# Sample attention scores in eight array tiles at once, keys laid out by quarter, and the third gather issued behind the second

### What is the reference?

```python
def masked_softmax(s, mask):
    s = jnp.where(mask, s.astype(jnp.float32), NEG)
    m = jnp.max(s, axis=-1, keepdims=True)
    e = jnp.exp(s - m) * mask
    return e / jnp.maximum(jnp.sum(e, axis=-1, keepdims=True), 1e-30)
...
def local_attend(q, pos, idx, valid, kv_g, kw, kw_pos):
    T = q.shape[0]
    n_key = N_SEL * L_SEL
    ks = kv_g[..., 0, :].reshape(T, KV_HEADS, n_key, HEAD_DIM)
    vs = kv_g[..., 1, :].reshape(T, KV_HEADS, n_key, HEAD_DIM)
...
    s = jnp.einsum('tghd,tgkd->tghk', q, ks) * SCALE
    o_sel = jnp.einsum('tghk,tgkd->tghd', masked_softmax(s, m_sel).astype(vs.dtype), vs)
...
    s = jnp.einsum('tghd,kgd->tghk', q, kw[:, 0]) * SCALE
    o_win = jnp.einsum('tghk,kgd->tghd', masked_softmax(s, m_win).astype(kw.dtype), kw[:, 1])
    return o_sel, o_win
...
    o = g[..., 0:1] * o_cmp + g[..., 1:2] * o_sel + g[..., 2:3] * o_win
```

### Which lines change?

Keys are no longer split in two halves but in two octets (`o`) of four chunks (`c`). Each score matmul takes 64 array rows (one kv group), 32 columns (the group's 32 queries) and 512 keys, and eight of them, four chunks by two groups, go to eight tiles of the array; group 0 writes bank 0 and group 1 bank 1. A group of scores is followed by one semaphore in place of two, the next group waits until both banks are saved, and the order of TensorE's work is changed. Six buffers hold turned keys in place of four. Rows of the scores now carry a key quarter and a query, the columns carry the kv group; so maxima and sums are folded over four row groups instead of two, separately for the two kv groups, and the mixing is done in two column parts. The selection mask is twice as wide and is copied by ScalarE in two steps. The gather of sample 2 is issued only when that of sample 1 has landed.

```diff
-    row, half = p % NS, p // NS
+    row, quarter = p % 32, p // 32
     rt2 = row % 8
-    tok = np.arange(P)[None, None, :] * 4 + 2 * half[:, None, None] + np.arange(2)[None, :, None]
-    put("win_mask", np.where(tok > rt2[:, None, None], 0.0, NEG))
+    tok = np.arange(P)[None, :] * 4 + quarter[:, None]
+    put("win_mask", np.where(tok > rt2[:, None], 0.0, NEG))
...
-        kT_cur = [rq(4 * P) for _ in range(4)]
+        KSLOTS = 6
+        kT_cur = [rq(4 * P) for _ in range(KSLOTS)]
...
                     act.wait_ge(blocks_picked, 1)
+                    nc.scalar.activation(sel_mask[32:NS], sel_mask[0:32], ACT.Copy).then_inc(mask_spread, 1)
+                if m == 2:
+                    act.wait_ge(mask_spread, 1)
                     nc.scalar.activation(sel_mask[NS:P], sel_mask[0:NS], ACT.Copy).then_inc(mask_spread, 1)
...
-            nc.vector.tensor_scalar(
-                sel_mask[0:NS, :, 2:P - 2].rearrange("p b (n c) -> p b n c", c=2),
-                cand[2][0:NS, :, 0:NCAND].unsqueeze(3).broadcast_to([NS, SB, NCAND, 2]), -0.5, NEG, ALU.is_ge, ALU.mult).then_inc(blocks_picked, 1)
+            for g in range(G):
+                ins = nc.vector.tensor_scalar(
+                    sel_mask[0:32, :, g * P + 2:(g + 1) * P - 2].rearrange("p b (n c) -> p b n c", c=2),
+                    cand[2][g * 32:(g + 1) * 32, :, 0:NCAND].unsqueeze(3).broadcast_to([32, SB, NCAND, 2]), -0.5, NEG, ALU.is_ge, ALU.mult)
+            ins.then_inc(blocks_picked, 1)
...
             load(1)
+            pool.wait_ge(sel_loaded[1], 32)
             load(2)
             for b in range(3, SB):
...
-            def scores(b, q):
-
-                n = 5 * b + q
-                if n >= 2:
-                    pe.wait_ge(chunk_saved, n - 1)
-                B = bank(n % 2)
-                if q < NPAIR:
-                    pe.wait_ge(kT_ready, 9 * b + 2 * q + 2)
-                    for h in range(2):
-                        ins = pe.matmul(B[h * NS:(h + 1) * NS, :], q_bd[:, b, :], kT_cur[(2 * q + h) % 4], start=True, stop=True)
-                else:
-                    pe.wait_ge(kT_ready, 9 * b + 9)
-                    for h in range(2):
-                        pe.matmul(B[h * NS:(h + 1) * NS, 0:WIN // 2], q_bd[:, b, :], kT_cur[0][:, h * WIN // 2:(h + 1) * WIN // 2], start=True, stop=True)
-                    for h in range(2):
-                        ins = pe.matmul(B[h * NS:(h + 1) * NS, WIN // 2:WIN // 2 + NS], q_bd[:, b, :], kT_new[:, h, :], start=True, stop=True)
+            def scores(b, o):
+
+                n = 3 * b + o
+                if n:
+                    pe.wait_ge(chunk_saved, n)
+                pe.wait_ge(kT_ready, 9 * b + (4, 8, 9)[o])
+                for c in range(4):
+                    for g in range(G):
+                        r, q = slice(g * HD, (g + 1) * HD), q_bd[g * HD:(g + 1) * HD, b, g * 32:(g + 1) * 32]
+                        B = bank(g)[c * 32:(c + 1) * 32, :]
+                        if o < 2:
+                            ins = pe.matmul(B, q, kT_cur[(9 * b + 4 * o + c) % KSLOTS][r, :], start=True, stop=True)
+                        else:
+                            ins = pe.matmul(B[:, 0:P], q, kT_cur[(9 * b + 8) % KSLOTS][r, c * P:(c + 1) * P], start=True, stop=True)
+                if o == 2:
+                    for c in range(2):
+                        for g in range(G):
+                            r, q = slice(g * HD, (g + 1) * HD), q_bd[g * HD:(g + 1) * HD, b, g * 32:(g + 1) * 32]
+                            ins = pe.matmul(bank(g)[c * 32:(c + 1) * 32, P:P + NS], q, kT_new[r, c, :], start=True, stop=True)
                 ins.then_inc(chunk_done, 1)
...
+                    for g in range(G):
+                        ins = pe.transpose(B[0:NS, 2 * P + (g + 1) * NS:2 * P + (g + 2) * NS], src[0:NS, NEW_AT + g * NS:NEW_AT + (g + 1) * NS],
+                                           ident[0:NS, 0:NS])
                 ins.then_inc(pt_done, 1)
-
-            O = [[bank(6)[h * NS + g * 32:h * NS + (g + 1) * 32, :] for g in range(G)] for h in range(2)]
 
...
+                    o, g = divmod(q, G)
                     for k in range(4):
-                        for h in range(2):
-                            for g in range(G):
-                                ins = pe.matmul(O[h][g][:, 0:HD], weights[:, k, h * NS + g * 32:h * NS + (g + 1) * 32],
-                                                raw_sel[b % 3][:, 16 * h + 4 * q + k, of(g)], start=(q + k == 0), stop=(h == 1 and q + k == 6))
+                        for c in range(4):
+                            ins = pe.matmul(O[c][:, g * HD:(g + 1) * HD], weights[:, k, c * 32:(c + 1) * 32],
+                                            raw_sel[b % 3][:, 16 * o + 4 * c + k, of(g)], start=(q + k == 0), stop=(o == 1 and k == 3),
+                                            skip_group_check=True)
                     ins.then_inc(values_done, 1)
...
             for b in range(SB):
                 for i in range(4):
                     turn_k(b, i)
-                scores(b, 0)
                 if b:
                     turn_p(b - 1, 0)
-                for q in (1, 2):
-                    turn_k(b, 2 * q + 2)
-                    turn_k(b, 2 * q + 3)
-                    scores(b, q)
-                    if b:
-                        turn_p(b - 1, q)
-                        values(b - 1, q - 1)
-                    if q == 1 and b >= 2:
-                        turn_out(b - 2)
+                scores(b, 0)
+                turn_k(b, 4)
+                turn_k(b, 5)
+                if b:
+                    turn_p(b - 1, 1)
+                    values(b - 1, 0)
+                if b >= 2:
+                    turn_out(b - 2)
+                turn_k(b, 6)
+                turn_k(b, 7)
+                if b:
+                    turn_p(b - 1, 2)
+                    values(b - 1, 1)
+                scores(b, 1)
                 turn_k(b, 8)
-                for q in (3, 4):
-                    scores(b, q)
-                    if b:
-                        turn_p(b - 1, q)
-                        values(b - 1, q - 1)
                 if b:
+                    turn_p(b - 1, 3)
+                    values(b - 1, 2)
+                scores(b, 2)
+                if b:
+                    turn_p(b - 1, 4)
+                    values(b - 1, 3)
                     values(b - 1, 4)
             turn_out(SB - 2)
...
 
-                freed = 5 * b if i < 4 else 5 * b + (3 if i == 8 else (i - 4) // 2 + 1)
-                if freed:
-                    act.wait_ge(chunk_done, freed)
-                copy(kT_cur[i % 4], bank(4 + n % 2)).then_inc(kT_ready, 1)
+                if n >= KSLOTS:
+                    before, j = divmod(n - KSLOTS, 9)
+                    act.wait_ge(chunk_done, 3 * before + j // 4 + 1)
+                copy(kT_cur[n % KSLOTS], bank(4 + n % 2)).then_inc(kT_ready, 1)
...
 
                 dve.wait_ge(o_turned, b + 1)
-                for h in range(2):
-                    ins = nc.vector.tensor_copy(mixT[h * HD:(h + 1) * HD, 0:4, SEQ + b * ST:SEQ + (b + 1) * ST],
-                                                bank(7)[0:HD, h * 32:(h + 1) * 32].rearrange("p (k t) -> p k t", k=4))
-                ins.then_inc(sample_saved, 1)
-
...
-            def masked(b, q):
+                nc.vector.tensor_copy(mixT[:, 0:4, SEQ + b * ST:SEQ + (b + 1) * ST],
+                                      bank(7)[:, 0:32].rearrange("p (k t) -> p k t", k=4)).then_inc(sample_saved, 1)
+
+            both = psum[:, 0:G, :]
+
+            def masked(b, o):
 
                 S = s_all[b % 2]
-                if b >= 2 and q == 0:
+                if b >= 2 and o == 0:
                     dve.wait_ge(pt_done, 5 * (b - 1))
-                n = 5 * b + q
+                n = 3 * b + o
                 dve.wait_ge(chunk_done, n + 1)
-                if q < NPAIR:
-                    dst = S[:, q * 512:(q + 1) * 512]
-                    nc.vector.tensor_tensor(dst.rearrange("p (r n) -> p r n", r=4), bank(n % 2).rearrange("p (r n) -> p r n", r=4),
-                                            sel_mask[:, b, :].unsqueeze(1).broadcast_to([P, 4, P]), ALU.add).then_inc(chunk_saved, 1)
+                if o < 2:
+                    dst = S[:, o * G * 512:(o + 1) * G * 512]
...
                     return
-                win, new = S[:, WIN_AT:WIN_AT + WIN // 2], S[:, NEW_AT:NEW_AT + NS]
-                mask = const("new_mask").rearrange("p (b n) -> p b n", b=SB)[:, b, :]
-                step(nc.vector.tensor_tensor(win, bank(n % 2)[:, 0:WIN // 2], const("win_mask"), ALU.add))
-                nc.vector.tensor_tensor(new, bank(n % 2)[:, WIN // 2:WIN // 2 + NS], mask, ALU.add).then_inc(chunk_saved, 1)
+                win, new = (x.rearrange("p (g n) -> p g n", g=G) for x in (S[:, WIN_AT:NEW_AT], S[0:NS, NEW_AT:S_W]))
+                mask = const("new_mask").rearrange("p (b n) -> p b n", b=SB)[0:NS, b, :]
```

(119 more changed lines are left out.)

56 lines of the change are left out of this document (20 added, 36 removed).

### What does the profiler show before the change?

One profiled execution on the slowest core, in us unless ns is written; L12 is line 12 of the kernel. 1 busy time (PEld: TensorE's weight loads), 2 busy tenths in 40 slices (PEclk: granted clock), 3 DMA queues, 4 the chain that ended last, 5 costly groups with the idle time before them and its releaser, 6 DMA issues.

```text
span 1473.9 us, 29400 instructions
## 1 busy us (share of the span) xinstructions
PE 1373.1 (93%) x11340; PEld 932.1 (63%) x11340; DVE 932.9 (63%) x1592; ACT 668.5 (45%) x1499; POOL 604.8 (41%) x554
## 2 busy tenths in 40 slices
PE   7999997887999869997998999999999999999996
PEld 4545553544444436564444888888888888888885
DVE  5787886785778736666478566666666665333333
ACT  6433325655667636664444444444444444321122
POOL 3234434794677621101474344433344431360523
PEclk9999997978999999998999999999999999999998
DMA  9357556000000075774332123333222227996733
GB/s 369 134 193 253 193 179 224 17 1 1 1 1 1 2 288 231 286 262 116 107 115 87 42 75 87 87 87 87 81 69 66 73 83 187 303 260 193 210 141 122
DMA packets 142712, 195.82 MB, mean 133 GB/s; under 512 B 5163, under 2 KB 121359, under 8 KB 139975
## 3 DMA queue, kind: packets, MB, share of 16 engines
q1 hardware_dynamic: 131039, 127.36, 28.4%
q0 software_dynamic: 11520, 67.11, 12.2%
q10 hardware_dynamic: 56, 0.01, 0.0%
HBM read 168.12 MB, written 30.75 MB: 135 GB/s over the span
## 4 chain that ended last, share of the span: by engine, by line
PE 34%; DVE 12%; issue 6%; ACT 5%; DMA 4%; POOL 2%; DVEq 1%; SPq 1%; ACTq 0%; POOLq 0%
PE psum L1971 24%; DVE arena L2398 3%; DMA arena<-in_w_gate 2%; DMA arena<-in_cache_kv_sel,sel_idx 2%; PE psum L1948 2%; PE psum L1220 2%; PE psum L1232 2%; DVE arena L2441 2%; ACT arena L2158 1%; DVE arena L2472 1%; PE psum L1258 1%; DVE arena L2447 1%; ACT arena L2212 1%; PE psum L1280 1%; ACT arena L2196 1%
## 5 line engine op out<-in xcount | busy, mean ns | idle before, releaser
L1971 PE MATMUL psum<-arena 128*128 128x272 f16 x5544 | 647.5, 279 | 7.9 <-DVE arena L2392 5.1
L1971 PEld LDWEIGHTS psum<-arena 128*128 128x128 f16 x5544 | 537.4, 97 | 116.6 <-DVE arena L2392 5.4
L2398 DVE SCALAR_TENSOR_TENSOR arena<-arena 128x512 f16<-128x512 f32 x154 | 139.8, 938 | 124.4 <-ACT arena L2158 124.4
L2909 PE MATMUL psum<-arena 128*128 128x512 f16 (+1 forms) x768 | 150.9, 354 | 0.0
L1130 POOL TENSOR_TENSOR arena<-arena 128x768 f32<-128x768 f32 (+3 forms) x96 | 131.4, 1383 | 5.0
L2665 POOL DMA_INDIRECT arena<-in_cache_kv_cmp,cmp_idx x64 | 78.8, 1231 | 132.3 <-PE psum L2934 96.9
L999 ACT ACTIVATE arena<-psum,arena 128x384 f32<-128x384 f32 (+3 forms) x192 | 104.6, 552 | 53.5 <-DVE arena L1043 23.1
L2909 PEld LDWEIGHTS psum<-arena 128*128 128x128 f16 x768 | 74.0, 97 | 71.8 <-issue 2.9
L1948 PE MATMUL psum<-arena 128*128 128x512 f16 (+1 forms) x432 | 96.6, 383 | 4.1 <-DVE arena L2343 4.1
L943 PE MATMUL psum<-arena 128*128 128x128 f32 x528 | 90.0, 295 | 9.4 <-POOL arena L1130 9.3
L2529 DVE SCALAR_TENSOR_TENSOR arena<-arena 128x1408 f16<-128x1408 f32 x28 | 57.0, 2040 | 62.1 <-ACT arena L2295 62.1
(11 more groups left out here) (309 smaller groups left out, 1929.5 us busy)
## 6 DMA issues: line engine op xcount, KB each, us to landing
arena<-in_w_down SPq DMA_DIRECT2D x40, 704.0 KB, 8.6
ops_dram<-arena SPq DMA_DIRECT2D x44, 272.0 KB, 2.6
arena<-ops_dram SPq DMA_DIRECT2D x4, 2992.0 KB, 11.1
arena<-in_w_gate SPq DMA_DIRECT2D x22, 512.0 KB, 5.2
arena<-in_w_up SPq DMA_DIRECT2D x22, 512.0 KB, 6.6
arena<-in_x_prompt SPq DMA_DIRECT2D x16, 512.0 KB, 4.4
arena<-in_w_in SPq DMA_DIRECT2D x8, 908.0 KB, 11.9
arena<-in_cache_kv_win SPq DMA_DIRECT2D x8, 512.0 KB, 3.3
```

The lines of the kernel that those rows point to most:

```text
L1971: ins = pe.matmul(out[:, 0:TC], w[wp][:, k, :], x[xp][:, k, c * TC:(c + 1) * TC], start=(first and k == 0 and i == 0), stop=(k == n_k - 1 ...
L2398: nc.vector.scalar_tensor_tensor(slots[w][name][1], raw_q[name], WS, slots[w][name][0], ALU.mult, ALU.subtract).then_inc(w_low, 1)
L2909: ins = pe.matmul(dst[:, 0:n], hT[s][xp][:, k, :], w_in[wp][:, k, c0:c0 + n], start=(k == 0 and i == 0), stop=(k == KD - 1 and i == 2))
```

### How long did it take before?

| | |
|---|---|
| time, median of 3 runs | 1474.55 us (1474.14 to 1475.42) |
| span of the profiled execution | 1473.9 us |
| TensorE matmul, share of the span | 1373.1 us, 93% |
| VectorE | 932.9 us, 63% |
| ScalarE | 668.5 us, 45% |
| GpSimd | 604.8 us, 41% |
| indirect gathers and other software queue | 67.11 MB, 12.2% of 16 engines' span |
| longest idle time of TensorE before a key transpose (L1220) that a gather ended, in the view of waits | 5.0 us |
| on the chain that ended last: gathers of `cache_kv_sel` | 2% |
| ditto: key transposes L1220, scores L1232, weight transposes L1258, values L1280 | 2%, 2%, 1%, 1% |

### Faster or slower?

Change in run time: +0.36%.

The changed kernel takes 1479.73 us (median of 5 runs, 1475.64 to 1482.83) against 1474.55 us: a ratio of 1.0036, 95% interval 1.002 to 1.0051. Ten more runs in another set gave 1476.92 us against 1472.57 us, ratio 1.0032 (1.0017 to 1.0047). It is slower by a third of a per cent. The traced execution is the quickest of the first five (1475.64 us, span 1473.4 us).

A forecast was written before the change was run, and what follows sets the result against it. TensorE was taken to set the pace at about 16.6 us per sample, then VectorE's ring at about 15.5 us. Sum: 1474.55 - 7 (seven periods) - 4.4 (gather 1) + 2.5 (given back) = about 1465.7 us, range 1457 to 1473.

The forecast's parts named there:

- TensorE's work: Sample stage: eight score matmuls run together in about 1 us, leaving about 14.4 us of TensorE per sample.
- VectorE closes a ring: Sample stage: VectorE's mask, copy of turned weights, values and second score group close a loop at about 15.5 us.
- The step that failed: Sample stage: gathers nearly as tight as the ring, one taking 15.99 us; about 1 us gained over seven periods, 7 us.
- A second term that was mis-sized: Gather 1, once only: alone, without gather 2 sharing the queues, it should land some 4.4 us sooner.
- Given back: Last sample's longer VectorE tail, about 1.5 us, and wider mask copies on ScalarE in the prompt part, about 1 us.
- The rival named in the prediction: Score time stays 4 us without row-half overlap, VectorE stretches periods by 1 us; about 1479 us, chance of slower 0.09.

### Why was the prediction wrong?

- **TensorE's work: right.** The prediction held that eight score matmuls in eight tiles of the array take about as long as two did. They do run together. A group of eight takes 1.10 us where two took 1.01, and TensorE's busy time per sample fell from about 16.3 to 13.8 us; 14.4 was forecast. The Trainium skill, "TensorEngine Tiling (Array Packing)", section "Key Properties", says that different tiles can load weights and multiply in parallel; the 1.10 us agree.

- **VectorE closes a ring at about 15.5 us per sample: right.** The new limit is mask, maximum, copy of turned weights, values, next score group, mask. Periods in which nothing disturbed it measured 15.37 and 15.38 us, before mostly 16.5 to 17.1. With the gathers of the last five samples left out they were 15.20 us against 16.62, every one. VectorE's busy time per sample rose from 11.3 to 12.7 us.

- **The step that failed: the gathers, called nearly as tight as the new ring, cost nothing in the sum.** The main cause of the outcome is that under running transfers TensorE's instructions arrive too late for the faster loop, and nearly all of its gain is lost: it stands still, runs at half clock behind the long standstills, and in part waits for gathers. In the traces six sample periods took 91.2 us in the changed kernel and 99.7 us in the one before with the gathers of samples 3 to 7 left out, but 100.4 and 100.8 us with all gathers. In time, the changed kernel without them took 1468.3 us in place of 1476.9, and the kernel before 1469.2 in place of 1472.6: the gathers cost 8.6 us after the change and 3.4 us before it. This 5.2 us turns 0.9 us of gain into 4.3 us of loss.

- **What the lost time is.** In the first trace of the changed kernel TensorE stood still five times for 7.2 us, waiting for nothing that the profile shows; the kernel before did so once for 0.51 us. Three of the five (3.55 us) fell under gathers. The other two, among them the longest of 2.96 us, fell in the last period, after the last gather, while the load of w_out filled the DMA engines; that period took 20.38 us, without the gathers 15.20. A second trace had three such standstills of 5.1 us, 3.5 of them in the last period under w_out, and three waits for gathers of 3.5 us. With the left-out gathers replaced by copies of the same size between DRAM buffers, for which no work waited, the changed kernel rose from 1468.3 to 1483.0 us, the kernel before only from 1469.2 to 1471.6: the loss does not need a wait for data. In all ten traces, each of the 25 standstills of 0.4 us or more in this stage ended 2.2 to 2.9 us after a 16 KB packet of the instruction queue had begun, and four packets of that queue, taken by their number from the same point on, began 2.4 to 5.8 us later with the gathers than without. With 48 of its 271 matmul records per sample left out, the changed kernel had no such standstill from 570 to 655 us under full gathers, one of 1.78 us later under w_out, and took 1470.9 us. That run also asked less work of TensorE (13.0 us busy per sample), though these matmuls were not in the ring. What fills the rest of the 2.2 to 2.9 us behind a packet that itself takes 0.9 to 1.5 us stays open.

- The Trainium skill, "Runtime: NRT & Kernel Launch", section "Instruction fetch mechanics", says that a sequencer fetches the next 16 KiB block over a DMA queue of its own while it executes, and that the cost is mostly hidden. The 16 KB packets agree; hidden it was in the kernel before (one idle time of 0.51 us in the whole stage), and not in the changed one.

- **A second term that was mis-sized: the first of the two gathers behind the prompt part would land 4.4 us sooner when alone. It landed 1.1 us sooner**, 13.30 us after its issue against 14.36, and TensorE's wait for it fell from 5.0 to 3.1 us. With the second gather issued right behind it again it took 13.43 us and the kernel 1478.25 us, so the new wait brought none of it. Where the 1.1 us come from stays open: the kernel before had 13.22 us with the later gathers left out, though both were issued together. The prediction gave no working for its 4.4 us; it reads as if the two gathers had shared the queue evenly. A gather of 4.19 MB with the first two window loads (1.05 MB) makes 5.24 MB, and at the 419 to 436 GB/s of that stretch this alone fills 12 to 12.5 us: the second gather had hardly slowed it.

- **The clock was not in the sum.** In the first trace each of the two long standstills was followed by 3.4 us at half clock, in which a score group took 1.97 us in place of 1.10. Over ten executions the mean granted clock was 0.966 for the changed kernel and 0.971 for the one before. It was lower without the later gathers too (0.967 against 0.971). In the 31 executions of the kernel before in that set, 0.001 less of mean clock went with about 0.9 us more of time (a fitted line). By that slope, an estimate, the lower clock went with some 4 us of the changed kernel's time with gathers and some 3 us without. At equal clock the two kernels would then be about level with gathers, and 5.7 us apart in their means without, near the 6.2 us of the two traced spans. Why the clock is lower without gathers wasn't shown: the one trace of that kernel is its quickest execution, at full clock in five of six periods and 0.93 in the last, when w_out was loaded.

- **Given back: 2.5 us forecast for VectorE's tail and wider mask copies, little found there.** The wider mask copies did not move the stage's start (537.5 against 537.7 us). From the seventh to the eighth mix the changed kernel took 10.38 us against 9.86 without gathers, 0.5 us where 1.5 was forecast. In its place 0.4 us lie outside the span (time less span is 2.2 us, before it was 1.8), and the part behind the stage took 790.6 us against 788.9 in the first two traces.

- **How much of the miss this covers.** 8.9 us of gain were forecast and 4.3 us of loss measured in the longer sets. Of these 13.2 us, 5.2 are the gathers' higher cost. The other 8 us were missing without the later gathers too: 3.3 to 4.4 us are the first gather, and the clock, by the estimate above, goes with some 3 us more. The rest is not assigned.

- **The rival named in the prediction**, that the row halves of the array do not overlap and VectorE stretches the periods, had the right sign and nearly the time (1479 us). That was luck: the row halves do overlap, and undisturbed periods were shorter and not longer.

### What carries over to other kernels?

Where transfers fill the DMA engines, ask how TensorE's instructions get in. A faster loop of more and shorter matmuls can lose in standstills what the array gains, and the profile shows it only as idle time with no releaser ("issue") and as a packet of the instruction queue that began shortly before the engine went on. Such a packet can begin before the idle time does, so look for it there too. To see what a transfer costs beyond its data, leave it out, then put back equal traffic that nobody waits for, in the old kernel as well as in the new. And when a change makes the next engine the limit, as VectorE here, the engine that was relieved gets idle time, and its clock has to be read over several executions, not in one.

### What was not expected of the hardware?

- One standstill of 3.8 us in TensorE's instructions under DRAM copies in packets of 65 KB, up to 1.96 us under gathers in packets of 16 KB, and 2.96 us under the load of w_out in packets of 4 KB. The kernel before had at most 0.51 us under the same gathers and w_out load, and 1.14 us with the copies.
- The loading of w_out alone did it: with no gather under way the changed kernel stood still for 2.53 us from 657.2 us, while DMA engines were at 96.7%.
- Every standstill ended 2.2 to 2.9 us after an instruction packet had begun, whether the DMA engines were full during it (101.7% under the gather at 623.61 us) or empty (0.1% under the copies at 656.21 us).
- Two gathers issued one behind the other hardly share: the first landed after 13.43 us with the second behind it and after 13.30 us alone.
